# Identity products ahead of four matrix products of a two-block transformer kernel

### What does this kernel compute?

```python
# first block, layer 0: mixer (pooling + neighbourhood attention), then squared-relu MLP
y = concatenate([pool_mixer(u[..., :D_POOL], ...), neighbourhood_attention(q, k, v, ...)], -1) @ w_out   # "w_out", 768 tokens
...
# first block, layer 1: recurrent mixer (wkv scan), readout
return ((yn + bonus) * g).astype(dtype) @ wo                                                             # "readout" (rw_wo), 512 tokens
...
# second block
mix = concatenate([o_mla, o_dil], axis=-1) @ w_o[l]                                                       # "w_o"
x = x + g1[:, None] * mix
h2 = rms_norm_2(x, g_ffn_norm[l]) * (1.0 + sc2[:, None]) + sh2[:, None]
u = causal_depthwise_conv(h2 @ w_up[l], w_conv[l], b_conv[l])                                             # "up"
gate, val = jnp.split(u, 2, axis=-1)
x = x + g2[:, None] * ((jax.nn.silu(gate) * val) @ w_down[l])
```

### What does the change do?

`gemm_split` gets an argument `held`. Ahead of TensorE's first product it issues `held` matmuls of the 128x128 float32 identity with itself into the PSUM place of the first output tile, which the first real product then overwrites (its first pass has start=True). Without a bridge they stand at the head of TensorE's part of the block; with one they stand behind the bridge's own matmuls. The counts are 13 for w_out, 8 for the readout, 13 for w_o and 10 for up. Elsewhere `held` is 0, and only the wait of `ph.open` is added.

```diff
-def gemm_split(core, phases, sides=None, bridge=None, woven=None, derived=(), loads=(), early=None):
+def gemm_split(core, phases, sides=None, bridge=None, woven=None, derived=(), loads=(), early=None, held=0):
...
             @block.tensor
             def _(pe):
-                if bridge is not None:
+                def hold(ph):
+
+                    ph.open(pe, 0)
+                    out = ph.place(0)[:, 0, 0:P] if ph.tokens > 512 else ph.place(0)[:, 0:P]
+                    for i in range(held):
+                        core.nc.tensor.matmul(out, core.ident[:, :], core.ident[:, :], start=True, stop=True)
+
+                if bridge is None:
+                    hold(phases[0])
+                else:
                     bridge.tensor(pe)
                     ph = phases[0]
+                    hold(ph)
                     pe.wait_ge(split.sem, ph.split0 + 2)
...
-                                        side=picks[0], bufs=3, sums=lambda n: (sums_mix, n))], sides, derived=derive(
+                                        side=picks[0], bufs=3, sums=lambda n: (sums_mix, n))], sides, held=13, derived=derive(
...
-                           loads=[(row, io["c_2"].to_broadcast([P, D]))], woven={("rw_wo", 3): [(silu, 0)]})
+                           loads=[(row, io["c_2"].to_broadcast([P, D]))], woven={("rw_wo", 3): [(silu, 0)]}, held=8)
...
-                sums=lambda n: (sums_mix, n))])
+                sums=lambda n: (sums_mix, n))], held=13)
...
-                    X[:, n, 0:SEQ], psum, col(gate2, n), X[:, n, 0:SEQ], ALU.mult, ALU.add)), DT, kcs=(8, 8, 6))], bridge=start)
+                    X[:, n, 0:SEQ], psum, col(gate2, n), X[:, n, 0:SEQ], ALU.mult, ALU.add)), DT, kcs=(8, 8, 6))], bridge=start, held=10)
```

### Where does the old version spend its time?

One profiled execution on the slowest core, in us unless ns is written; L12 is line 12 of the kernel. 1 busy time (PEld: TensorE's weight loads), 2 busy tenths in 40 slices (PEclk: granted clock), 3 DMA queues, 4 the chain that ended last, 5 costly groups with the idle time before them and its releaser, 6 DMA issues. The chain is left out here.

```text
span 2913.5 us, 66580 instructions
## 1 busy us (share of the span) xinstructions
PE 2668.3 (92%) x29368; PEld 2323.9 (80%) x29368; DVE 1803.3 (62%) x2834; ACT 1163.3 (40%) x1813; POOL 33.9 (1%) x46
## 2 busy tenths in 40 slices
PE   8999989999999899588888877899998999899998
PEld 4977989999998698477777776788886776688887
DVE  6656875655545745478888855755567545566642
ACT  5226443222222533355555524433334447444421
POOL 0011000000000000000000000000000000000000
PEclk9999989999997799799999998899998999899999
DMA  7320224333422222300100013455532120222232
GB/s 264 129 88 30 87 91 131 123 122 129 136 92 91 81 92 80 129 23 27 32 26 27 27 35 102 150 192 176 176 116 76 37 75 2 73 94 94 98 96 81
DMA packets 90081, 271.61 MB, mean 93 GB/s; under 512 B 9586, under 2 KB 14834, under 8 KB 89716
## 3 DMA queue, kind: packets, MB, share of 16 engines
q1 hardware_dynamic: 85236, 257.67, 27.0%
q10 hardware_dynamic: 4608, 10.49, 1.0%
HBM read 251.60 MB, written 16.52 MB: 92 GB/s over the span
## 5 line engine op out<-in xcount | busy, mean ns | idle before, releaser
L447 DVE TENSOR_TENSOR weights_low<-raw_weights,weights_high 128x1024 fp32r<-128x1024 f32 (+2 forms) x333 | 357.3, 1075 | 697.0 <-ACT weights_high L412 696.3
L412 ACT ACTIVATE weights_high<-raw_weights 128x1024 fp32r<-128x1024 f32 (+2 forms) x333 | 311.4, 937 | 950.9 <-PE psum L237 921.1
L237 PE MATMUL psum<-mlp_in_high,weights_high 128*128 128x512 f32 (+1 forms) x1120 | 372.1, 369 | 21.6 <-DVE mlp_in_low L987 16.4
L237 PE MATMUL psum<-mlp_in_high,weights_low 128*128 128x512 f32 (+1 forms) x1120 | 370.5, 368 | 0.0
L237 PE MATMUL psum<-mlp_in_low,weights_high 128*128 128x512 f32 (+1 forms) x1120 | 370.5, 368 | 0.0
L237 PEld LDWEIGHTS psum<-mlp_in_high,weights_high 128*128 128x128 f32 x1120 | 209.2, 190 | 49.6 <-issue 17.6
L237 PE MATMUL psum<-hidden_high,weights_low 128*128 128x384 f32 (+1 forms) x768 | 229.5, 352 | 0.0
L237 PE MATMUL psum<-hidden_low,weights_high 128*128 128x384 f32 (+1 forms) x768 | 229.5, 352 | 0.0
L237 PE MATMUL psum<-hidden_high,weights_high 128*128 128x384 f32 (+1 forms) x768 | 229.4, 352 | 0.0
L237 PEld LDWEIGHTS psum<-mlp_in_low,weights_high 128*128 128x128 f32 x1120 | 209.4, 190 | 24.4
L237 PEld LDWEIGHTS psum<-mlp_in_high,weights_low 128*128 128x128 f32 x1120 | 209.2, 190 | 24.3
(11 more groups left out here) (509 smaller groups left out, 5160.7 us busy)
## 6 DMA issues: line engine op xcount, KB each, us to landing
raw_weights<-in_mlp_w SPq DMA_DIRECT2D x96, 512.0 KB, 4.3
mod_space<-in_ada SPq DMA_DIRECT2D x56, 512.0 KB, 3.7
pool_u<-in_ada SPq DMA_DIRECT2D x56, 512.0 KB, 3.7
raw_weights<-in_w_up SPq DMA_DIRECT2D x44, 512.0 KB, 3.2
raw_weights<-in_mlp_w SPq DMA_DIRECT2D x64, 256.0 KB, 3.2
work<-in_ada SPq DMA_DIRECT2D x21, 512.0 KB, 5.1
raw_weights<-in_w_down SPq DMA_DIRECT2D x16, 512.0 KB, 3.5
raw_weights<-in_w_in SPq DMA_DIRECT2D x12, 512.0 KB, 4.2
```

The source lines that it names most:

```text
L237: last = nc.tensor.matmul(out[:, a, :] if wide else out, w[:, cols], x[:, at, t0:t1], start=first, stop=final)
L412: nc.scalar.activation(halves_of(ph, j)[0], raw_of(ph, j), ACT.Copy).then_inc(high.sem, 1)
L447: nc.vector.tensor_tensor(lo, raw_of(ph, j), hi.bitcast(F32), ALU.subtract).then_inc(split.sem, 1)
```

### What were the times without the change?

| | |
|---|---|
| median of 3 runs | 2908.01 us (2904.05 to 2910.32) |
| profiled execution | 2915.27 us, its span 2913.5 us |
| TensorE matmul busy | 2668.3 us (92%) |
| VectorE busy | 1803.3 us (62%) |
| ScalarE busy | 1163.3 us (40%) |
| mean granted TensorE clock | 0.953 of full speed |

### What was predicted before the run?

TensorE, at half clock where the change acts, was taken as the bound. Gains of 2.7 + 0.9 + 2.2 + 2.3 = 8.1 us, 6.5 of it expected, gave 2901.5 us, range 2896.0 to 2907.5.

### What happened to the run time?

The edit hardly moved the run time (-0.24%).

The changed kernel takes 2902.63 us (median of 22 runs, 2897.14 to 2917.71) and the kernel before 2910.26 us (22 runs, 2902.67 to 2919.13). The ratio is 0.9976, with a 95% interval from 0.9966 to 0.9986: about 7.0 us faster (2910.26 x 0.0024), give or take 3. The two medians themselves lie 7.6 us apart.

What follows compares the result with a forecast made beforehand.

Steps and rivals of the forecast that it cites:

- The mechanism: Ahead of w_out, readout, w_o and up: small float32 matmuls fill TensorE's idle times against half clock; no work is removed.
- The slow stretch: First products at half clock: winnable 2.7 us in w_out, 1.4 less 0.5 in readout, 2.2 in w_o, 2.3 in up.
- The cost of the holds: Ahead of the four stages' products: each 128-column float32 matmul costs about 0.22 us at full clock, 0.45 at half.
- The step that missed: the readout: Readout: eight matmuls at half clock take 3.6 us, ending 0.5 us late; seven slow products give 1.4 us, less 0.5.
- The allowance for the clock: Over all four places: 6.5 us expected of the summed 8.1, as the clock may drop before a hold or rise late.
- the way to the other side: Small matmuls at half clock outlast preparation 2.5 us (w_out, w_o), 0.5 (readout): 2913.5 us; slower by over 0.2%: 0.05.

### Why the prediction held, and the step of it that missed

The forecast was 2901.5 us, from 2896.0 to 2907.5, with about 6.5 us gained; 2902.63 us and about 7.0 us were measured. The mechanism was the one forecast, in three stages of four.

**The main cause is the granted clock of the first products of w_out, w_o and up.** Before, TensorE stood idle for about 5 us while the first operands were split, its clock was at 1.2 GHz (0.50) when they came, and the first nine pairs (w_out), eleven (w_o) and thirteen to fourteen (up) products ran at half speed. With identity products in the gap (the hold) it was at 2.4 GHz (1.00) from the first product on. From ScalarE's first weight panel to the norm sums behind the products, w_out took 2.64 us less and w_o 2.25; up took 2.23 us less from ScalarE's table load to its third panel. With these three holds and none in the readout the kernel kept the whole gain (ratio to the kernel before 0.9965, 0.9949 to 0.9981); with the readout's alone it took as long as the kernel before (0.9999, 0.9986 to 1.0012). With all four in place but one streamed column for each product instead of 128, the clock fell, the products were slow again and the gain was gone (1.0012, 0.9995 to 1.0029). So it is not the added waits, the code or the issue of instructions.

**The slow stretch as the size of the gain.** The prediction put the gain at the lost time of the slow products: 2.7 us for w_out, 2.2 for w_o, 2.3 for up. Between the traces of the kernel before and of the changed one 2.64, 2.25 and 2.23 were measured. In up the prediction had held the gain under that of its slow products (2.8 us) because ScalarE delivers a tile only every 1.5 us, and so it was: the first two panels took 10.93 us in the chain instead of 13.18, 2.25 less, and some products at full clock started up to 0.32 us apart instead of 0.23. All three stages are followed by work bound by TensorE, and nothing was given back: the norm sums and the third panel came earlier by the same time. That the sizes agree to 0.1 us is partly luck, as other executions gave others: w_out took 72.64 and 72.74 us without a hold and 70.00 us in three traces with one, but w_o 48.92 and 49.41 against 46.67, 46.71 and 48.13, and up 23.63 and 22.30 against 21.39 to 21.40. A hold was worth 2.6 to 2.7 us in w_out, 0.8 to 2.7 in w_o and 0.9 to 2.2 in up.

**The cost of the holds.** An identity product was put at 0.22 us at full clock, in proportion to its 128 columns; 13 took 3.14 us, 0.24 each. The size was right, the reason was not: with one column they took as long (ten at half clock 4.26 us, against 4.34 with 128). With 128 columns the thirteen ended 0.2 us before w_out's first operand and just at w_o's, so neither first product was later (3.33 and 3.06 us after the panel, as before). Up's ten at half clock took 4.34 us and ended 0.84 us early.

**The step that missed: the readout.** The prediction had the eight identity products ahead of the readout save seven slow products, 1.4 us, and cost 0.5 us of delay, 0.9 net. The hold ran at half clock, as put, and delayed the first product by 0.31 us, less than put. But the clock had not risen at the hold's end: six products were still slow, and the stage took 48.30 us against 48.19. In an execution without that hold it took 48.92 us, with eleven slow products. So eight identity products came out between 0.1 us worse and 0.6 better in these traces, and the timed runs show nothing. In w_out and w_o the clock was still at 1.00 from the attention when the hold began; in the readout it was at 0.50. So it was in up, but there 5.2 us lay between the hold's start and the first operand (2520.82 to 2526.01), and in the readout only 3.1 us. After a hold that starts at 0.50 the clock rose 4.1, 4.0 and 4.9 us later in up, in three traces; in the readout 6.1 us later in two traces with eight products and 2.8 us in one with sixteen. What sets that time was not tried. With sixteen the products were fast at once and the start 1.50 us later than with eight, 48.53 us in all.

**The allowance for the clock.** 6.5 of a summed 8.1 us were forecast because the clock may fall ahead of a hold or rise late. The measured 7.0 us fall short of 8.1 by about what the readout failed to bring; the allowance covered that without having named it, and so the closeness of the total is partly luck. A late rise is what the readout had. A fall came in one execution, about 1 us into w_o's hold: there its 13 took 4.77 us instead of 3.14 and w_o 48.13 us instead of 46.67, of the 48.92 without. That is in part the way to the other side that the prediction had named, holds at half clock that outlast the preparation: the first product came 1.4 us later than without a hold, but at full clock. The Trainium skill, TensorE: Matmul & The Clock Gate, section "What's actually happening", calls the number of slow matmuls at a kernel's start "run-variable": the same kernel measures 6, 11 or 14 of them. The traces agree for a stage in the middle of a kernel: the readout without a hold had seven in one and eleven in another. The same section says that "the default state is throttled, and activity releases the throttle"; that agrees with up in the changed kernel, where the clock went from 0.50 to 1.00 under the hold.

**A profile's span is not the gain.** The two profiled executions differ by 16.7 us, of which 7.0 lie in the changed stages. The stretch between w_out and the readout, which the change does not touch, took 1404.1 to 1416.1 us in six traces; the longest and one of the shortest belong to two kernels with the same program up to its end. Why that stretch scatters was not tried; the mean clock of whole traces, 0.953 to 0.959, scatters too.

### What carries over to other kernels?

Where TensorE waits a few microseconds for operands between two dense stages and its clock is still high when the throwaway matmuls begin, they are worth most of the half-speed stretch that would follow, here 0.8 to 2.7 us a place and execution; size them to end before the operands come at full clock, and give them full streams of columns (with 128 the clock stayed at 1.00 in five of six such places, with 1 in neither of two; nothing between was tried). Where the clock is already low, the gap must also be long enough for it to rise before the operands come. The rise came 2.8 to 6.1 us after the start here: a gap of 5.2 us was enough in up in three traces, once by only 0.3 us, and one of 3.1 us in the readout was not, in two. There the throwaway matmuls only took the place of slow products, with eight as with sixteen. Read such a gain from the stretch between two fixed points of each trace, and time it over many runs, as single executions scatter by more than it.

### What was not expected of the hardware?

A float32 identity product with 1 column occupied TensorE as long as one with 128: 26 records (13 products) took 3.56 us with one column (clock partly at 0.50) and 3.14 us with 128 (clock at 1.00), and 20 records at half clock took 4.26 and 4.34 us. Its weight load was recorded busy all the while and may set that time; no run changed it. Yet the two are not the same to the clock: after the one-column products of w_out it was at 0.50 and after the full ones at 1.00, though both traces show TensorE busy without a gap while they ran. A busy TensorE in the records is no promise of a full clock.
